# The fourth probability row of each attention unit: its division by the sum, moved from VectorE to ScalarE

## What was changed

The multiplication of row 3 by the reciprocal of its sum leaves VectorE's `invert` and becomes a ScalarE copy with a scale (`divide`). ScalarE waits for the reciprocal. In a unit's turns the division stands behind the high part of the turn after the one in which row 3 was exponentiated, or, where that was the unit's last turn, behind the turns; `move_values` of ScalarE comes after it. VectorE keeps the reciprocal.

```diff
@@ ScalarE
+            def divide(u, qi):
+                r, qt = 4 * u + qi, 4 * (u % 2) + qi
+                row = prob[:, prob_at(qt):prob_at(qt + 1)]
+                act.wait_ge(s_rc, r + 1)
+                hi(row, row, rsm[:, r % 4:r % 4 + 1]).then_inc(s_pd, 1)
+
@@ move_turned of ScalarE
                         exponential(u + 1, qi)
+                    if kt and row_at(u, kt - 1) == 3:
+                        divide(u + 1, 3)
                     if kt == 1 and u:
                         move_weighed(u - 1)
                     if u == UNITS - 1 and kt >= 2:
                         move_rotary(kt - 2)
+                if u + 1 < UNITS and row_at(u, 4 * blk + 3) == 3:
+                    divide(u + 1, 3)
@@ ahead of the units
             for qi in range(4):
                 exponential(0, qi)
+            divide(0, 3)
@@ invert of VectorE
                 nc.vector.reciprocal(rsm[:, s], sm[:, s]).then_inc(s_rc, 1)
-                if qi == 3:
-                    qt = 4 * (u % 2) + 3
-                    row = prob[:, prob_at(qt):prob_at(qt + 1)]
-                    dve.wait_ge(s_rc, r + 1)
-                    nc.vector.tensor_scalar(row, row, rsm[:, s], None, ALU.mult).then_inc(s_pd, 1)
```

## The program it belongs to

```python
def block(args):
    i, qlb, qrb = args
    s = (jnp.einsum('bqhr,bkr->bhqk', qlb, c_kv)
         + jnp.einsum('bqhp,bkp->bhqk', qrb, k_r)).astype(jnp.float32)
    qpos = i * Q_BLOCK + jnp.arange(Q_BLOCK)
    s = jnp.where(kpos[None, :] <= qpos[:, None], s, -jnp.inf)
    p = jax.nn.softmax(s, axis=-1).astype(c_kv.dtype)
    return jnp.einsum('bhqk,bkr->bqhr', p, c_kv)
```

## Baseline

| | |
|---|---|
| median of 3 runs | 1322.11 us (1321.09 to 1323.36) |
| the profiled execution | 1322.68 us, span 1321.0 us, granted clock 0.990 |
| busy over the span | PE 97%, DVE 63%, ACT 39%, POOL 32% |
| chain that ended last | PE 83%, DVE 8%, issue 3%, ACT 2%, DMA 2%, POOL 1% |
| busy from 325 to 375 us (within attention) | PE 47.4, DVE 36.6, ACT 31.7, POOL 20.3 of 50 us |

### Profiler output for the unedited kernel

One profiled execution on the slowest core, in us unless ns is written; L12 is line 12 of the kernel. 1 busy time (PEld: TensorE's weight loads), 2 busy tenths in 40 slices (PEclk: granted clock), 3 DMA queues, 4 the chain that ended last, 5 costly groups with the idle time before them and its releaser, 6 DMA issues.

```text
span 1321.0 us, 23688 instructions
## 1 busy us (share of the span) xinstructions
PE 1282.6 (97%) x9274; PEld 1202.8 (91%) x9274; DVE 834.7 (63%) x1258; ACT 514.8 (39%) x902; POOL 424.7 (32%) x279
## 2 busy tenths in 40 slices
PE   8999999999999999999999999999999999999997
PEld 7788998888787569999999999999999999999987
DVE  5884166777775436178945455354644479899977
ACT  6323235666665333025322232222222234544462
POOL 2633344453432126741243434344434300000000
PEclk8999998999998999999999999999999999999999
DMA  9311102000027535530222122212222289757503
GB/s 325 134 62 33 33 20 74 5 21 1 17 68 263 174 150 200 190 103 21 98 74 85 62 81 88 74 65 81 81 74 90 71 328 344 252 179 259 172 1 135
DMA packets 70376, 151.56 MB, mean 115 GB/s; under 512 B 9138, under 2 KB 16690, under 8 KB 69842
## 3 DMA queue, kind: packets, MB, share of 16 engines
q1 hardware_dynamic: 70290, 150.39, 33.6%
HBM read 127.80 MB, written 22.56 MB: 114 GB/s over the span
## 4 chain that ended last, share of the span: by engine, by line
PE 83%; DVE 8%; issue 3%; ACT 2%; DMA 2%; POOL 1%; SPq 0%; DVEq 0%; POOLq 0%; ACTq 0%
PE ps L1013 25%; PE ps L1014 24%; PE ps L1015 24%; PE ps L1242 2%; DMA araw<-in_w_dn 2%; PE ps L1300 1%; PE ps L1362 1%; PE ps L1254 1%; PE ps L1255 1%; DVE nmx L2389 1%; ACT pTH L1635 1%; PE ps L1021 1%; PE ps L1327 1%; DVE pTL L2406 1%; DVE prob L2383 0%
## 5 line engine op out<-in xcount | busy, mean ns | idle before, releaser
L982 POOL TENSOR_TENSOR ws<-wraw,ws 128x1024 fp32r<-128x1024 f32 x50 | 124.5, 2490 | 214.1 <-ACT ws L1635 214.1
L1013 PE MATMUL ps<-bHL,aHL 128*128 128x272 f32 x616 | 178.3, 289 | 4.3 <-DVE bHL L2834 4.1
L1015 PE MATMUL ps<-bHL,aHL 128*128 128x272 f32 x616 | 177.2, 288 | 0.0
L1014 PE MATMUL ps<-bHL,aHL 128*128 128x272 f32 x616 | 177.1, 288 | 0.0
L2677 DVE TENSOR_TENSOR bufP<-bufP,ps 128x544 f32<-128x544 f32 x66 | 47.5, 721 | 134.3 <-PE ps L1015 132.0
L1635 ACT ACTIVATE ws<-wraw 128x1024 fp32r<-128x1024 f32 x55 | 58.4, 1062 | 172.6 <-PE ps L1015 168.7
L1013 PEld LDWEIGHTS ps<-bHL,aHL 128*128 128x128 f32 x616 | 116.0, 188 | 5.6 <-DVE bHL L2834 5.6
L1014 PEld LDWEIGHTS ps<-bHL,aHL 128*128 128x128 f32 x616 | 116.0, 188 | 0.0
L1015 PEld LDWEIGHTS ps<-bHL,aHL 128*128 128x128 f32 x616 | 115.9, 188 | 0.0
L1005 POOL TENSOR_TENSOR rt<-ms,mhalf 128x3 f32<-128x3 f32 (+1 forms) x3 | 4.4, 1463 | 250.5 <-DVE ms L2868 250.5
L1635 ACT ACTIVATE aHL<-araw 128x512 fp32r<-128x512 f32 x66 | 41.7, 632 | 97.5 <-PE ps L1015 58.3
(11 more groups left out here) (378 smaller groups left out, 4463.6 us busy)
## 6 DMA issues: line engine op xcount, KB each, us to landing
araw<-in_w_dn SPq DMA_DIRECT2D x121, 256.0 KB, 3.5
wraw<-in_w_gu SPq DMA_DIRECT2D x44, 512.0 KB, 3.5
cp<-in_cache SPq DMA_DIRECT2D x64, 272.0 KB, 4.8
ab<-acts SPq DMA_DIRECT2D x34, 272.0 KB, 5.1
raw<-in_w_out SPq DMA_DIRECT2D x16, 512.0 KB, 4.5
acts<-bufC SPq DMA_DIRECT2D x22, 272.0 KB, 2.1
xt<-in_x_tok SPq DMA_DIRECT2D x9, 512.0 KB, 5.7
x<-x2s SPq DMA_DIRECT2D x8, 544.0 KB, 6.4
```

Of the source, the lines that this page charges most:

```text
L982: pool.tensor_tensor(w[:, 1, :], w_source(j), w[:, 0, :], ALU.subtract).then_inc(cw_lo, 1)
L1013: nc.tensor.matmul(out, wh, xh, start=start, stop=False)
L1014: nc.tensor.matmul(out, wh, xl, start=False, stop=False)
L1015: return nc.tensor.matmul(out, wl, xh, start=False, stop=stop)
```

## Measured

Change in run time: +0.29%.

The kernel with the change takes 1327.54 us (median of nine runs, 1326.14 to 1328.53); the kernel before, run nine times in the same comparison, takes 1323.69 us. The ratio is 1.0029, 95% interval 1.0019 to 1.0038: slower, by 2.5 to 5.0 us. The profiled execution took 1327.86 us, its span 1325.9 us, granted clock 0.991.

What follows compares the result with a forecast made beforehand. TensorE's waits at the joints of prompt attention's 16 units, on hand-overs between ScalarE and VectorE, were taken as the bound. 1.9 + 0.5 + 0.4 - 0.3 = 2.5 us slower; predicted 1324.5 us, between 1321.5 and 1327.0.

Steps and rivals of the forecast that it cites:

- The values' copy held up in ScalarE's order: After units 0, 4, 8 and 12, ScalarE's division pushes the copy of the values by 0.48 us, four times, 1.9 us.
- The last turns of units 1, 5, 9 and 13: ScalarE makes turn 7's high part after its 0.65 us division; last product about +0.1 us later, 0.5 us in four.
- the wide rows behind units 2, 6, 10 and 14: After these units the probabilities come 0.3 us later behind matmuls that cover most of it: 0.4 us in four.
- The stalled divisions: After units 3 and 7, removing the 2.31 us division beside GpSimd's pass gives only 0.15 us each, 0.3 us in all.
- strongest way to the other side: Stalled divisions free more, units after 1, 5, 9, 13 gain 0.49 us: 4 us off, 1320.5 us; over 0.2% faster: 0.10.
- The clock: In prompt attention, about 228 to 440 us, the granted clock is full, so only TensorE's waits at the joints are counted.

## Looking back

### Why the prediction was wrong: nothing covered the longer division behind units 2, 6 and 10

The forecast was 1324.5 us, between 1321.5 and 1327.0, 2.4 us above the 1322.11 us known then and most likely within 0.2%. Measured was 1327.54 us, +0.29% (+0.19 to +0.38%) against the kernel before in the same comparison: the direction of the forecast, but above its range. The main cause of the loss is that a wide division takes 1.15 us on ScalarE against 0.75 us on VectorE and that both places where this tells were on TensorE's path: in the trace 1.70 us at the joints (passages to the next unit) behind units 0, 4, 8 and 12 and 1.15 us behind units 2, 6 and 10, of 3.4 us in all.

- **The values' copy held up in ScalarE's order** was forecast at 0.48 us four times, 1.9 us (its own times, 239.12 and 238.62, give 0.50); it measured 0.41 to 0.44 us, 1.70 us. Right, in mechanism and size. With the divisions of units 1, 5, 9 and 13 put back on VectorE these steps were -0.02 us in sum, and with an equally long division kept on VectorE -0.03 us: the longer division costs there only because it stands ahead of the copy on ScalarE.
- **The last turns of units 1, 5, 9 and 13** were forecast to lose 0.1 us each, since ScalarE makes the high part of the last turn, turn 7, only behind the division; they measured 0.13 to 0.18 us, 0.60 us against 0.5. Right; with the narrow rows on VectorE the loss was 0.01 us.
- **The step that failed: the wide rows behind units 2, 6, 10 and 14 "come 0.3 us later behind matmuls that cover most of it", 0.4 us in four.** Behind units 2, 6 and 10 the matmuls cover nothing: 1.15 us in three. In the kernel before the division ended at 260.35 and the fourth transpose, the only one that reads row 3, started at 260.43, in its turn 0.11 us behind the third: the division came just in time, and any longer one is waited for almost in full. What hid it is that the four transposes stand as one line (260.10, 0.62 us) with no wait. With the wide rows of units 3, 7, 11 and 15 back on VectorE the steps behind 6 and 10 were -0.04 and 0.00 us; with a 1.22 us multiply on VectorE and nothing moved they were 0.42 to 0.46 us. Only behind unit 14 did other matmuls cover the division, as forecast: it ended at 424.25, and the transposes began at 426.76 without a wait.
- **The stalled divisions** behind units 3 and 7, 2.31 us beside GpSimd's 2.37 us pass, were forecast to give back 0.15 us each although the chain ran through them; they gave 0.02 and 0.05 us. With only the narrow rows moved the joints behind units 3, 7 and 11 gained 0.09 us in all, since the values' copy, released by TensorE, ends when it did; the forecast's strongest way to the other side, 4 us off by these stalls and by units 1, 5, 9 and 13, is thereby closed. The Trainium skill, "SBUF — State Buffer", section "Who interferes with whom", calls the port pair of VectorE and GpSimd an exclusive lock held for the whole instruction, in issue order. The trace agrees in the main: the division that started 0.33 us behind GpSimd's pass ended 0.27 us behind it, a little sooner than a whole division later; the one behind unit 11 without such a pass took 0.49 us, and on ScalarE it took its usual 0.72 us beside the same pass.
- **The clock** was counted as full from 228 to 440 us. In the kernel before it was 0.82 between 228 and 232 us and 0.86 between 418 and 442 us, and 1.00 between, where the joints of these sums lie.
- **The sum**: 1.9 + 0.5 + 0.4 - 0.3 = 2.5 us forecast; 1.70 + 0.60 + 1.15 - 0.07 = 3.4 us in the trace. The joints behind 2, 6 and 10 make most of this gap of 0.9 us. Of the 3.0 us between 1324.5 and 1327.54 us another 1.6 us are the level, and the last 0.5 us lie within the interval of the measurement: over nine runs the kernel before took 1323.69 us, 1.6 us above its first three, from which the forecast started. The loss against that level, 3.85 us (2.5 to 5.0), is less than the 4.9 us that the range allowed above 1322.11 us: the term that was too small and the level together put the time above the range.

### What to carry to other kernels

Moving work to a less busy engine is priced by two things at each place: how much longer the instruction is there, and what stands behind it in that engine's order; busy shares of 63% and 39% said nothing of either. A slower instruction costs nothing only where its reader has other work left when the faster one ends, so compare the two end times, and when a group of instructions is drawn as one, ask which of them reads the result. A stall on the chain is worth only its lead over the next-latest input of whatever waits.

### What the runs showed of the hardware

TensorE's granted clock made steps as large as half of this change. Between 418 and 442 us it was 0.86 before and after the change, 0.79 with the rows of units 1, 5, 9 and 13 back, and 0.93 in the other three traces; 0.07 of 24 us is 1.7 us, and the traces' delays jumped by +1.6 and -1.5 to -1.6 us there. One of them in steps of 6 us, from the trace with the rows of units 3, 7, 11 and 15 back (busy time of each engine, granted clock, DMA share, GB/s):

```profile
418.00:424.00 6.00, 5.89 (x46) 5.26 (x45) 3.28 (x7) 2.61 (x6) 2.91 (x2) 1.00 0.66 195
424.00:430.00 6.00, 6.00 (x22) 2.81 (x24) 1.45 (x3) 3.23 (x7) 0.00 (x0) 0.72 1.03 390
430.00:436.00 6.00, 6.00 (x32) 2.84 (x29) 2.80 (x5) 3.34 (x7) 0.00 (x0) 1.00 0.44 161
```

TensorE was busy 5.89 of the 6 us before the clock fell from its full level of 2.4 GHz to a mixture of that and 1.2 GHz, and was back at full in the next 6 us. Single executions of one kernel spread over 2.4 us (nine of the changed kernel) to 6.5 us (31 of the kernel before), while the joints inside attention that an edit left alone repeat within 0.05 us from trace to trace, but for the unexplained 0.3 us behind unit 2 in two of them.
